# Sums of squares interleaved with the stages that make their input, and attention lookahead 3 for 2, in an eight-core encoder layer

### Which function is being tuned?

```python
def run_layer(x, c, ...):                       # D_MODEL 1024, 8 heads x 64, D_FF 4096
    h = modulate(rmsnorm(x, g1), sh1, sc1)
    q, k, v, logf, bg, u = mix_inputs(h, w_in, b_f)
    att = attend(q, k, v, logf)                 # causal softmax(q k * scale + F_q - F_k) v
    cv, conv_state = short_conv(u, conv_prev, w_conv)
    merged = concatenate([rmsnorm(att, g_att), rmsnorm(bg * cv, g_conv)])
    x = x + gt1 * (merged @ w_out)
    h = modulate(rmsnorm(x, g2), sh2, sc2)
    x = x + gt2 * (square(relu(h @ w_up)) @ w_down)
    return x, k, v, logf, conv_state
# then: y = modulate(rmsnorm(x, g_final), sh, sc)
```

### What was edited?

The norm helper's loop is split into `rms_feed` (one chunk: square, matmul with ones) and `rms_finish`. At the three norms over 1024 features the feeds are placed among the operations of the stage before, two chunks behind (first and second norm), or between the blocks of the down projection and after it (final norm), with a PSUM bank of their own. The norm of the convolution keeps `rms_bc`. The attention lookahead LOOK becomes 3. Half of the copies of y out of PSUM go to VectorE.

```diff
+    def rms_feed(b, i, n, src, W):
+        sl = sq[:, i % 2, 0:W]
+        tt("pool" if i % 2 == 0 else "dve", sl, src, src, ALU.mult)
+        mm(PS(b, 0, W), onesB.all(), sl, start=(i == 0), stop=(i == n - 1))
+
+    def rms_finish(b, nfeat, W, out_rstd):
+        act(out_rstd, PS(b, 0, W), AF.Ln, bias=small_eps, scale=1.0 / nfeat)
+        act(out_rstd, out_rstd, AF.Exp, scale=-0.5)
...
                 cp("act", xT[:, c, 0:W], PS(b, 0, W))
-            rms_bc([xT[:, c, 0:W] for c in range(8)], D, W, rstd[:, 0:W])
+                if c >= 2:
+                    rms_feed(7, c - 2, 8, xT[:, c - 2, 0:W], W)
+            rms_feed(7, 6, 8, xT[:, 6, 0:W], W)
+            rms_feed(7, 7, 8, xT[:, 7, 0:W], W)
+            rms_finish(7, D, W, rstd[:, 0:W])
...
-            LOOK = 2
+            LOOK = 3
...
                 stt(xT[:, cc, 0:W], PS(b, 0, W), modc[:, si, 2, cc:cc + 1], xT[:, cc, 0:W], ALU.mult, ALU.add)
+                if cc >= 2:
+                    rms_feed(7, cc - 2, 8, xT[:, cc - 2, 0:W], W)
...
-            rms_bc([xT[:, c, 0:W] for c in range(8)], D, W, rstd[:, 0:W])
+            rms_feed(7, 6, 8, xT[:, 6, 0:W], W)
+            rms_feed(7, 7, 8, xT[:, 7, 0:W], W)
+            rms_finish(7, D, W, rstd[:, 0:W])
...
                     s = wblock(wdn_b, "wdn_b", oc * 1024, half * 512, half * 4 + oc)
+                    if half == 1 and oc >= 1:
+                        for c_ in ((0, 1), (2,), (3,))[oc - 1]:
+                            rms_feed(4, c_, 8, xT[:, c_, 0:W], W)
...
-            rms_bc([xT[:, c, 0:W] for c in range(8)], D, W, rstd[:, 0:W])
+            for c_ in range(4, 8):
+                rms_feed(4, c_, 8, xT[:, c_, 0:W], W)
+            rms_finish(4, D, W, rstd[:, 0:W])
...
-                    cp("act", yst[0:TW, ysl, half * 512:(half + 1) * 512], PS(b, 0, 512, 0, TW))
+                    cp("act" if half == 0 else "dve", yst[0:TW, ysl, half * 512:(half + 1) * 512], PS(b, 0, 512, 0, TW))
```

More of the change, by code:

```diff
@@ L608, in run_sequence @@
                 cp("act", xT[:, c, 0:W], PS(b, 0, W))
-            if cfg.get("STAGE", 9) <= 0.1:
-                continue
-            rms_bc([xT[:, c, 0:W] for c in range(8)], D, W, rstd[:, 0:W])
+                if c >= 2:
[3 more added lines that the diff above has]
+            rms_finish(7, D, W, rstd[:, 0:W])
             for c in range(8):
```

### Where does the old version spend its time?

How to read it: one execution, slowest core, us unless ns; L and a number is a source line. 1 busy time by engine, 2 the same in 40 slices (tenths; PEclk the granted TensorE clock), 3 DMA queues, 4 the chain that set the end, 5 groups by cost and what they waited for, 6 DMA issues and landing times.

```text
span 6403.5 us, 90724 instructions; the slowest of 8 cores (6385.3 to 6403.5 us)
## 1 busy us (share of the span) xinstructions
PE 4660.3 (73%) x26764; PEld 2315.2 (36%) x27236; DVE 2252.4 (35%) x4459; ACT 2036.2 (32%) x4029; POOL 1842.3 (29%) x2893
## 2 busy tenths in 40 slices
PE   3048686868777787777778686868777787777764
PEld 1023333333333434334333333333333434334343
DVE  0033433334342433423333433334342433423332
ACT  0020414060532516327030404060432616327022
POOL 1012223232231423315222223232231423315232
PEclk7569798979888888889889798989888898889865
DMA  9954241413223041230425241414223041230354
GB/s 118 119 105 139 66 132 59 139 47 125 73 79 119 21 138 41 81 117 2 119 81 150 66 132 50 147 48 123 75 77 121 21 135 44 81 118 2 112 166 120
DMA packets 517893, 593.91 MB, mean 93 GB/s; under 512 B 41328, under 2 KB 475504, under 8 KB 516592
## 3 DMA queue, kind: packets, MB, share of 16 engines
q1 hardware_dynamic: 452448, 444.95, 23.6%
q0 software_dynamic: 18736, 41.98, 5.5%
q10 hardware_dynamic: 46240, 101.14, 4.4%
HBM read 562.48 MB, written 92.70 MB: 102 GB/s over the span
## 4 chain that ended last, share of the span: by engine, by line
PE 56%; DVE 10%; ACT 9%; issue 8%; POOL 7%; DMA 7%; another core or an unknown queue 2%; DVEq 0%; ACTq 0%; POOLq 0%; SPq 0%
PE ps L398 53%; POOL vsraw L734 3%; PE ps L403 3%; ACT u L415 2%; DVE tmpA L418 2%; DVE vsraw L734 2%; POOL u L418 2%; ACT hT L415 2%; POOL sq L418 2%; ACT rstd L415 1%; DMA win_b<-w_in 1%; DVE u L431 1%; DVE sq L418 1%; ACT xT L415 1%
## 5 line engine op out<-in xcount | busy, mean ns | idle before, releaser
L398 PE MATMUL ps<-hT,wring 128*128 128x512 bf16 (+1 forms) x6400 | 1451.1, 382 | 192.3 <-ACT hT L415 77.0
L415 ACT ACTIVATE u<-ps 128x512 bf16<-128x512 f32 (+5 forms) x2568 | 1222.9, 525 | 401.2 <-PE ps L398 361.2
L398 PE MATMUL ps<-u,wring 128*128 128x512 bf16 (+1 forms) x5328 | 1147.1, 374 | 189.7 <-DVE u L431 107.5
L398 PE MATMUL ps<-vsraw,u 128*128 128x65 bf16 (+1 forms) x8712 | 898.4, 207 | 451.6 <-POOL vsraw L734 295.1
L398 PEld LDWEIGHTS ps<-hT,wring 128*128 128x128 bf16 x6528 | 628.1, 101 | 1005.1 <-issue 351.6
L398 PEld LDWEIGHTS ps<-vsraw,u 128*128 128x128 bf16 (+1 forms) x8712 | 617.0, 104 | 942.2 <-issue 840.3
L398 PE MATMUL ps<-qpad,kT 128*128 128x512 bf16 (+4 forms) x2384 | 922.0, 397 | 1.8 <-DVE yst L760 1.3
L415 ACT ACTIVATE rstd<-ps,small 128x512 f32<-128x512 f32 (+1 forms) x68 | 45.1, 663 | 2709.8 <-PE ps L398 2477.6
L734 POOL TENSOR_TENSOR vsraw<-Vp,expD 128x260 bf16<-128x260 bf16 (+2 forms) x1284 | 754.9, 591 | 516.3 <-PE ps L398 369.8
L734 DVE TENSOR_TENSOR vsraw<-Vp,expD 128x260 bf16<-128x260 bf16 (+2 forms) x1284 | 523.4, 414 | 1007.4 <-POOL vsraw L734 551.4
L398 PEld LDWEIGHTS ps<-u,wring 128*128 128x128 bf16 x5440 | 518.7, 100 | 811.8 <-issue 232.5
(11 more groups left out here) (90 smaller groups left out, 2503.6 us busy)
## 6 DMA issues: line engine op xcount, KB each, us to landing
wring<-wup_b SPq DMA_DIRECT2D x136, 1024.0 KB
wring<-wdn_b SPq DMA_DIRECT2D x136, 1024.0 KB
wring<-win_b SPq DMA_DIRECT2D x102, 1024.0 KB
wring<-wout_b SPq DMA_DIRECT2D x34, 1024.0 KB
u<-xp ACTq DMA_DIRECT2D x64, 512.0 KB, 8.9
yp<-yst ACTq DMA_DIRECT2D x64, 512.0 KB, 2.7
kp<-u ACTq DMA_DIRECT2D x64, 256.0 KB, 3.7
vp<-u ACTq DMA_DIRECT2D x64, 256.0 KB, 4.5
```

What stands on the lines that cost most here:

```text
L398: add("pe", lambda e: e.matmul(out.ap, lhsT=lhsT.ap, rhs=rhs.ap, start=start, stop=stop, skip_group_check=True), reads=[lhsT, rhs] + list( ...
L415: add("act", lambda e: e.activation(out.ap, in_.ap, func, bias=b, scale=s), reads=rd, writes=[out])
```

### What were the times without the change?

| what | value |
|---|---|
| time, median of 3 runs | 6405.07 us (6396.46 to 6542.42) |
| profiled execution: its time / its span | 6405.07 us / 6403.5 us |
| TensorE matmul busy | 4660.3 us (73%) |
| VectorE, ScalarE, GpSimd busy | 2252.4, 2036.2, 1842.3 us |
| value matmuls (from Vs): busy, idle before them | 898.4 us, 451.6 us (most: GpSimd's Vs tile, 295.1) |
| matmuls with ones (from sq): busy, idle before them | 190.7 us, 302.5 us |
| chain that ended last: TensorE, VectorE, ScalarE, GpSimd | 56%, 10%, 9%, 7% |

### What was predicted before the run?

The prediction took attention to be bound by scaled-V tiles and value matmuls running in turn through shared cells: 6405 + 670 - 40 - 128 = about 6900 us. It predicted 6890 us, range 6650 to 7080.

### Faster or slower?

Run time went up by 15.2%.

The kernel with the change takes 1.1518 times as long as the kernel before (95% interval 1.1478 to 1.1559): the profiled execution took 7363.76 us against 6405.07 us. Some executions of either kernel ran with the cores of a die at a lower granted clock and took longer (so the medians over all are 7516 and 6542 us); they are left out of the comparison.

A forecast was written before the change was run, and what follows sets the result against it.

The forecast's parts named there:

- the turn between engines: Attention: scaled-V tile and value matmuls run in turn through shared 128-byte cells, 0.99 us a step instead of 0.60.
- free fourth step: Attention: in one step of four the value matmuls do not wait behind the shared cell; it stays at about 0.5 us.
- 1920 steps: Attention: of 2568 steps, those left without the sample's 264 and 384 that start behind the shared cell; +670 to +750 us.
- the lower end, 670 us: Attention: low end of the turn's cost of +670 to +750 us, the figure used in the forecast's sum.
- the forecast's price: Attention: 0.35 to 0.39 us added to each of 1920 steps by the turn.
- the earlier score matmul: Attention at the diagonals: lookahead 3 issues the score matmul earlier, which gives perhaps 40 us back.
- the squares: RMS norms: interleaving gains about 4 us each after the transposes and the down projection, 2 x 4 x 16 = 128 us.
- nothing at the output projection: Norm after the output projection: odd squares queue on VectorE behind the residual add and stall TensorE, so no gain.

### Why was the forecast right in direction and in the turn between engines, and half the size?

**The main cause.** The change makes the kernel 15% slower because lookahead 3, with slots of scaled V that share a 128-byte cell with their neighbours, makes three value-matmul groups in four wait for the tile of three steps later. That tile waits for the matmuls of the step before, in the same slot, so TensorE and the engine that scales V take turns. Measured: prompt attention went from 1607 to 2610 us, +1003 us of a span that grew by 959 us: 686 us in the ordinary steps away from the diagonal, 325 us in the steps at the diagonal, and 8 us back in the others. With only the slots set 640 instead of 520 bytes apart, at the same lookahead, sizes and program order, attention took 1370 us and the kernel 6114 us. With only the lookahead put back to 2, attention took 1603 us and the kernel 6350 to 6357 us. Neither the lookahead alone nor the interleaved squares cost this; lookahead and shared cells together do.

**Right: the turn.** The forecast took four steps in the new order as handoff, tile, handoff, matmuls three times over and one free step, 3.97 us. Where TensorE kept its full clock, in a run with the score matmul doubled and everything else of the change kept, four steps took 1.22 + 0.98 + 1.21 + 0.56 = 3.97 us, each part within 0.07 us of the forecast's; that the sums agree to the last digit is chance. The free fourth step, the one whose slot does not border on the tile being written, is in the trace too.

**Wrong: the clock was taken as given.** The forecast charged 1920 steps 0.35 to 0.39 us each. It used the value matmuls' duration of the kernel before, where the granted clock was 0.98, and took the lower end, 670 us; the sum gives no reason for 0.35, since 0.99 - 0.60 is 0.39. After the change a group of value matmuls waits 0.36 to 0.60 us for its tile in three steps of four, and the granted clock in a stretch of attention is 0.50. The matmuls take 0.38 to 0.43 us instead of 0.29 to 0.32, and four steps 4.52 instead of 3.97 us. The 1344 ordinary steps of the prompt, away from the diagonal, lost 686 us, 0.51 us each, where the forecast's price gives 470 to 524 us. With the score matmul doubled, at a higher clock, they took 152 us less, about what is missing. That the clock costs about 150 us is an estimate, since that run also issues a second score matmul, and it was no faster as a whole. The Trainium skill ("TensorE: Matmul & The Clock Gate", Part 1) says that the throttled clock is the default and that activity releases it. The trace agrees in direction: 0.50 in the change, 0.98 in the same order with more matmuls in the waits.

**Wrong: the diagonal was counted as a gain.** The forecast gave 40 us back there, for the earlier score matmul, and charged the steps beside it no more than any other. In groups with 8 key tiles or more, the three steps before the diagonal and the four on it went from 566 to 891 us, +325 us; the forecast's prices give 448 x 0.35 to 0.39 - 40 = 117 to 135 us. There the turn holds a longer chain than tile and matmuls: where GpSimd makes the tile, it does so only after it has multiplied the step's exponentials by the triangular mask, and that product waits for the exponential. Value matmuls held by the shared cell waited 1.99 us in the row read, instead of 0.36 to 0.60. With the slots set apart these steps took 522 us. Only in a group that is all diagonal did the forecast gain appear: 30.1 us before, 27.4 us after.

**Wrong: the squares were over-valued.** The forecast gave about 4 us per group after the transposes and after the down projection, and nothing at the output projection, -128 us in all. The part of the kernel outside attention gained 39 us (43 us with the lookahead put back to 2). Between the reciprocal roots of successive norms, over 16 groups with the lookahead at 2, 1995 instead of 2032 us pass up to the final norm, 468 instead of 476 up to the first norm, and 549 instead of 542 up to the second.
- After the down projection the tail fell from 7.42 to 4.06 us, but four ones-matmuls moved into the dense stream, about 0.24 us each (eight of that width take 1.89 us in a stream): 3.36 - 0.94 = about 2.4 us a group, against (2032 - 1995) / 16 = 2.3 measured.
- Among the transposes TensorE now waits for squares and copies between the chunks, and the tail that went came back as these waits: over 15 groups the tail fell from 78 to 23 us, and the transposes grew from 70 to 121 us. Of the 8 us gained up to the first norm, about 5 lie in the copies of y.
- At the output projection the forecast held: TensorE idles 1.60 us for an odd square, which stands behind the residual add on VectorE.

### What carries over to other kernels?

Before a software pipeline is deepened, go through the dependences that the scheduler will draw, at its granularity: two slots that share one tracking cell couple a reader to a writer several steps ahead, and one step more of lookahead can turn a harmless order into a strict turn. Slots padded to the cell size (640 for 520 bytes here) took prompt attention from 2610 to 1370 us. Price the places where the regular order breaks by themselves: here, where GpSimd had a mask product to make first, the steps at the diagonal lost 0.41 us each, where the forecast had the diagonal gain. When a new wait is forecast on TensorE, price the matmuls beside it at the lower clock as well. A reduction moved into a dense stage is worth only the tail that it takes away, less the matmuls that it adds there and the waits behind an engine that still has other work queued.

### What did the runs show that was not expected?

The granted clock fell and rose with TensorE's waits: 0.98 in the stretch of attention before, 0.50 with waits of 0.36 to 0.60 us in three steps of four, and 0.98 again when a second score matmul filled part of the same waits. Half the clock cost far less than half the speed, 4.52 against 3.97 us in four steps, since most of the turn is the tiles (0.63 and 0.43 us at either clock) and the handoffs between the engines (0.11 to 0.25 us each). And filling the waits to win the clock back did not pay: prompt attention took 2619 us with the second score matmul and 2610 us without it.
